# Small steps of the hybrid layers change places in a two-block fp32 transformer kernel

### Which function is being tuned?

```python
def hybrid_layer(x, w_in, w_out, ...):
    proj = x @ w_in                     # 1024 x 3864
    (rq, rk, rv, rg, nq, nkc, nvc, nks, nvs, nkw, nvw, ng, ngl, lx, lg) = jnp.split(proj, IN_SPLIT_POINTS, axis=-1)
    y_ret = retention(rq, rk, rv) * jax.nn.silu(rg)
    y_nsa = nsa(nq, nkc, nvc, nks, nvs, nkw, nvw, ngl, cmp_pos, cmp_w) * jax.nn.silu(ng)
    y_lru = rg_lru(lx, conv_w, conv_b, w_a, b_a, w_x, b_x, lam) * jax.nn.silu(lg)
    y = jnp.concatenate([y_ret, y_nsa, y_lru], axis=-1) @ w_out
    return layer_norm(DEEPNORM_ALPHA * x + y, ln_g, ln_b)

# inside nsa: a compressed branch beside the selected and the window branch
    kc = blocks(k_c + pos) @ cmp_w[0]   # 15 compressed rows of 64, same for vc
    p_c = masked_softmax(q @ kc.T, m_c)
    o_c = p_c @ vc
# inside rg_lru: constants of the recurrence from lam
    log_a = -LRU_C * r * jax.nn.softplus(-lam)
```

### What was edited?

No instruction is added or taken away. Per layer: on TensorE one dense step moves from before the compression (unit 0) to unit 1, between that unit's transposes and its output; the transposes of the compressed weights move from the end of unit 5 to right behind unit 6's weight transposes. On VectorE the copy of the compressed rows moves from unit 1 to unit 0, ahead of a split, and the first half of the gate's product into unit 14. On ScalarE the copy of the transposed compressed weights moves ahead of unit 6's softmaxes, and a split goes from unit 12 to 13, followed by the gate's first half. In layer 0 alone the parameters of the recurrence move from unit 6 to unit 2 on VectorE, with a wait for their DMA, and their exponential on ScalarE to the front of unit 2.

```diff
-        AHEAD_B = [3, 0] + [3, 3] * 4 + [2, 2] * 2 + [1, 1]
+        AHEAD_B = [2, 1] + [3, 3] * 4 + [2, 2] * 2 + [1, 1]
...
# TensorE
-                small = {7: lambda: lru_gates(l), 9: ...
+                small = {6: lambda: compressed_transposes(l), 7: lambda: lru_gates(l), 9: ...
                 late = {0: lambda: compress(l), 1: lambda: compressed_operands(l), 2: lambda: compressed_scores(l),
-                        5: lambda: compressed_transposes(l), 7: lambda: compressed_output(l, 0), 8: ...
+                        7: lambda: compressed_output(l, 0), 8: ...
...
# ScalarE
-                def hook6():
+                def front6():
                     act.wait_ge(cmp_t, l + 1)
                     act.activation(cmp_PT, ps7[:, 0:256], ACT.Copy).then_inc(cmp_pt, 1)
+
+                def hook6():
                     splits(b + 2, 1)
+
+                def front2():
                     if l == 0:
                         lru_exponentials()
...
+                def hook13():
+                    splits(b + 4, 0)
+                    take(b + 4, 0)
+
...
-                              12: lambda: splits(b + 4, 0), 14: hook14}, front={8: front8})
-                take(b + 4, 0)
+                              13: hook13, 14: hook14}, front={2: front2, 6: front6, 8: front8})
...
# VectorE
             def lru_params():
+                dve.wait_ge(lru_in, 16 * 2)
...
                 def hook2():
                     compressed_operands(l)
+                    if l == 0:
+                        lru_params()
                     splits(b + 1, 1)
...
                     rotate()
-                    if l == 0:
-                        lru_params()
...
                 def hook14():
+                    take(b + 4, 0)
                     mixed_lo(l, 0)
                     lru_operand(l)
 
-                units(l, 16, {0: lambda: splits(b + 1, 0), 1: lambda: compressed_rows(l), 2: hook2, ...
+                def hook0():
+                    compressed_rows(l)
+                    splits(b + 1, 0)
+
+                units(l, 16, {0: hook0, 2: hook2, ...
-                take(b + 4, 0)
```

More of the change, by code:

```diff
@@ L1285, in hybrid @@
                 ahead(3)
-                small = {7: lambda: lru_gates(l), 9: lambda: retention_scores(l, (0, 1)), 10: lambda: retention_scores(l, (2, 3)),
+                small = {6: lambda: compressed_transposes(l), 7: lambda: lru_gates(l), 9: lambda: retention_scores(l, (0, 1)), 10: lambda: retention_scores(l, (2, 3)),
                          11: lambda: retention_output(l)}
                 late = {0: lambda: compress(l), 1: lambda: compressed_operands(l), 2: lambda: compressed_scores(l),
-                        5: lambda: compressed_transposes(l), 7: lambda: compressed_output(l, 0), 8: lambda: retention_transposes(l),
+                        7: lambda: compressed_output(l, 0), 8: lambda: retention_transposes(l),
                         10: lambda: compressed_output(l, 1), 14: lambda: retained_acts(l)}
@@ L2413, in hook14 @@
                 def hook14():
+                    take(b + 4, 0)
                     mixed_lo(l, 0)
                     lru_operand(l)
-                units(l, 16, {0: lambda: splits(b + 1, 0), 1: lambda: compressed_rows(l), 2: hook2, 3: hook3, 4: lambda: splits(b + 2, 0),
+                def hook0():
+                    compressed_rows(l)
+                    splits(b + 1, 0)
+                units(l, 16, {0: hook0, 2: hook2, 3: hook3, 4: lambda: splits(b + 2, 0),
                               5: hook5, 6: hook6, 7: lambda: splits(b + 2, 1), 8: hook8, 9: hook9,
                               10: hook10, 11: hook11, 12: lambda: retention_norm(l), 13: lambda: splits(b + 4, 0), 14: hook14})
-                take(b + 4, 0)
                 gated_output(l, 0)
```

### Where does the old version spend its time?

The page is one execution under the profiler, slowest core; times in us unless marked ns, Lnnn a source line. Parts: engine busy times, 40 slices in busy tenths (PEclk is TensorE's granted clock), DMA queues, the critical chain, the costliest instruction groups (busy, mean ns, idle before and its releaser), DMA issues.

```text
span 924.7 us, 13991 instructions
## 1 busy us (share of the span) xinstructions
PE 903.6 (98%) x5688; PEld 772.9 (84%) x5688; DVE 625.0 (68%) x1081; ACT 487.6 (53%) x732; POOL 38.3 (4%) x66
## 2 busy tenths in 40 slices
PE   9999999999999999998999999999999999999998
PEld 7987788887788888766999988888777799998886
DVE  5469978678888897775666653447678586665441
ACT  5545645646655754554555543336577465554330
POOL 2400010000000001010000000000001000000000
PEclk9999999999999999999999999999999999999999
DMA  8842354642245559460466555665464256655540
GB/s 301 302 146 91 93 192 131 220 134 104 93 137 160 178 208 273 160 159 1 148 206 193 184 182 186 205 200 187 169 181 148 92 188 193 198 195 184 182 159 23
DMA packets 79199, 154.58 MB, mean 167 GB/s; under 512 B 5543, under 2 KB 7879, under 8 KB 79136
## 3 DMA queue, kind: packets, MB, share of 16 engines
q1 hardware_dynamic: 75120, 142.81, 47.2%
q0 software_dynamic: 3872, 10.81, 4.5%
q10 hardware_dynamic: 144, 0.07, 0.0%
HBM read 152.57 MB, written 1.11 MB: 166 GB/s over the span
## 4 chain that ended last, share of the span: by engine, by line
PE 70%; DVE 17%; ACT 7%; issue 4%; DMA 2%; SPq 0%; DVEq 0%; ACTq 0%
PE ps L723 14%; PE ps L725 13%; PE ps L724 13%; PE ps L754 7%; PE ps L755 7%; PE ps L756 7%; DVE w_lo L1826 6%; ACT w_hi L1346 2%; DMA w_raw<-in_a_w_qkv 1%; PE ps L1028 1%; DVE area L2177 1%; DVE area L2317 1%; DVE area L2099 1%; ACT y_tok L1477 1%; PE ps_mid L1203 1%
## 5 line engine op out<-in xcount | busy, mean ns | idle before, releaser
L1826 DVE TENSOR_TENSOR w_lo<-w_raw,w_hi 128x2048 fp32r<-128x2048 f32 (+1 forms) x134 | 302.2, 2261 | 175.9 <-ACT w_hi L1346 175.8
L1346 ACT ACTIVATE w_hi<-w_raw 128x2048 fp32r<-128x2048 f32 (+1 forms) x134 | 252.8, 1890 | 200.1 <-PE ps L725 147.5
L723 PE MATMUL ps<-w_hi,act_hi 128*128 128x512 f32 (+1 forms) x456 | 182.0, 399 | 1.4 <-ACT area L1364 0.8
L725 PE MATMUL ps<-w_hi,act_lo 128*128 128x512 f32 (+1 forms) x456 | 175.0, 384 | 0.0
L724 PE MATMUL ps<-w_lo,act_hi 128*128 128x512 f32 (+1 forms) x456 | 174.6, 383 | 0.0
L723 PE MATMUL ps<-w_hi,hid 128*128 128x512 f32 x296 | 116.1, 392 | 0.5 <-DVE area L1877 0.5
L725 PE MATMUL ps<-w_hi,hid 128*128 128x512 f32 x296 | 115.3, 389 | 0.0
L724 PE MATMUL ps<-w_lo,hid 128*128 128x512 f32 x296 | 115.2, 389 | 0.0
L754 PE MATMUL ps<-act_hi,w_hi 128*128 128x256 f32 x384 | 110.7, 288 | 0.4 <-DVE act_lo L2021 0.4
L755 PE MATMUL ps<-act_lo,w_hi 128*128 128x256 f32 x384 | 107.6, 280 | 0.0
L756 PE MATMUL ps<-act_hi,w_lo 128*128 128x256 f32 x384 | 107.5, 280 | 0.0
(11 more groups left out here) (356 smaller groups left out, 1231.6 us busy)
## 6 DMA issues: line engine op xcount, KB each, us to landing
w_raw<-in_ffn_w SPq DMA_DIRECT2D x64, 1024.0 KB, 5.3
w_raw<-in_w_in SPq DMA_DIRECT2D x22, 1024.0 KB, 5.5
w_raw<-in_a_w_qkv SPq DMA_DIRECT2D x18, 1024.0 KB, 5.1
w_raw<-in_b_w_qkv SPq DMA_DIRECT2D x12, 1024.0 KB, 5.1
w_raw<-in_w_out SPq DMA_DIRECT2D x8, 1024.0 KB, 5.0
w_raw<-in_b_w_o SPq DMA_DIRECT2D x4, 1024.0 KB, 5.0
w_raw<-in_w_in SPq DMA_DIRECT2D x8, 256.0 KB, 5.5
w_raw<-in_w_in SPq DMA_DIRECT2D x4, 512.0 KB, 3.6
```

What stands on the lines that cost most here:

```text
L723: pe.matmul(o, ah, wh, start=first, stop=False)
L725: mm = pe.matmul(o, al, wh, start=False, stop=last)
L1346: act.activation(w_hi[:, c % RING, :, 0:n], w_raw[:, c % RAW, :, 0:n], ACT.Copy).then_inc(w_hi_done, 1)
L1826: dve.tensor_tensor(lo, w_raw[:, c % RAW, :, 0:n], hi.bitcast(F), ALU.subtract).then_inc(w_lo_done, 1)
```

### How fast was the old version?

| | before |
|---|---|
| median of 3 runs | 926.95 us |
| the profiled execution | 926.48 us, span 924.7 us |
| granted clock of TensorE, mean | 0.998 |
| PE busy (matmul) | 903.6 us, 98% |
| VectorE (DVE) busy | 625.0 us, 68% |
| ScalarE (ACT) busy | 487.6 us, 53% |
| DMA, mean | 167 GB/s |

### Faster or slower?

Run time went down by 0.73%.

The changed kernel takes 919.58 us (median of 4 runs, 919.1 to 920.18) beside 927.0 us for the kernel before: ratio 0.9927, 95% interval 0.9911 to 0.9943. The forecast was 921.3 us, 919.4 to 923.9.

The account below looks back on a forecast made before the run. TensorE, busy 98% of the span, was taken to bound the kernel: 7.4 us of stops minus about 1.5 is 5.9, worth 5.7, giving 921.3 us, 8 in 10 between 919.4 and 923.9.

Parts of the forecast that it names:

- the short stops that TensorE made at small steps of the two hybrid layers: TensorE's listed waits in the hybrid layers, 4.2 us in layer 0 and 3.2 in layer 1, taken to go one by one.
- about 1.5 that would come back elsewhere: Stops of about 0.6 us in layer 0 and 0.4 in layer 1, plus a few tenths for delayed retained parts.
- VectorE's idle times could hold the compressed rows and the recurrence parameters: Rows copied into 3.56 us idle before a split; parameters, 3.6 us, into a 3.91 us idle stretch, removing the L1221 and L896 stops.
- a rest of 0.6 us at the transposes of these weights: Layer 0: TensorE, some 1.6 us earlier, meets the compressed weights' transposes at about 82.2 while VectorE's weights end at 82.9.
- the way to a slower kernel: ScalarE, stopped in units 2 and 13, releases copies over 2 us late in both layers, ending at 929; slower: 0.03.
- a stop of ScalarE at the gate's half in unit 13: Half of the slower case: ScalarE stops there and releases its copies for TensorE over 2 us late in both layers.
- 0.4 us would come back in layer 1: A stop of about 0.4 us said to remain in layer 1 at the compressed weights' transposes, as 0.6 in layer 0.
- the 1.0 forecast for the two layers: The stops said to remain at the compressed weights' transposes: about 0.6 us in layer 0 and 0.4 in layer 1.
- forecast of 5.7 us: Whole gain: 7.4 us of stops minus about 1.5 is 5.9, worth 5.7 after the odd tenth lost.
- the half microsecond kept for retained parts that early takes would delay: Part of the about 1.5 us deducted: early takes may delay the retained parts by a few tenths.

Follow-up runs that it names:

- the second trace of the changed kernel: The changed kernel itself measured once more, nothing put back, beside the kernel before: 918.52 us beside 925.79, ratio 0.9928.

### Why was the prediction right?

The forecast was 921.3 us, 919.4 to 923.9, for a kernel of 926.95, from one argument: TensorE is busy nearly all the time, the change adds and removes no work, so it is worth the short stops that TensorE made at small steps of the two hybrid layers, 7.4 us of them (the rows add up to 7.3), less about 1.5 that would come back elsewhere. The kernel takes 919.58 us, 7.4 less than the 927.0 measured beside it (ratio 0.9927, 0.9911 to 0.9943). That is 0.2 us inside the fast end of the range.

Two words are needed: a unit is one head of one attention branch, 16 in a layer; a split is the rounding of a chunk of weights into a high part by ScalarE and a low part by VectorE. The compressed rows and weights are small steps of one attention branch.

The main cause is what was named: TensorE's stops in the hybrid layers went. The waits of 0.2 us and more between 50 and 135 us and between 195 and 275 us fell from 7.3 to 1.2 us, and the time in which TensorE had no matmul in work fell by 6.7 us of a span shorter by 6.8, at the same busy time of TensorE and ScalarE and 0.7 us less of VectorE. No single move carries it. Put back one at a time, they cost, by stops and positions in the traces: the compressed rows copied behind a split again 2.2 us, the compressed weights' transposes and their copy 2.0, ScalarE's last split and the gate's half 1.2, the dense step 0.7, the recurrence parameters 0.7. These make 6.8 us; between executions of the same mean granted clock, few of each, the same five make 7.3, beside a gain of 7.3 in that measurement (918.52 beside 925.79). The medians of all executions make 14.9: there the lower clock of some executions is counted too. The Trainium skill, "Perfetto Trace Analysis", section "Optimization Strategies", advises, where the matmul engine idles for others, to work on the engines that block it; the traces agree here, with 6.7 us of idle time removed by order alone.

Point by point:

- That VectorE's idle times could hold the compressed rows and the recurrence parameters was right. The idle stretch of 3.91 us before a split became 0.66, and the stops for the rows (0.9 and 1.1 us) and for VectorE's copy ahead of the retention scores (1.1 us) are not in the list any more.
- That some of it would come back in layer 0 was right in its size, roughly, and wrong in its reason. I took VectorE's gapless run from its split at 69.95 us to the compressed weights at 82.9 as fixed in time, and put a rest of 0.6 us at the transposes of these weights. That step failed: the run begins when ScalarE's split releases it, and it moves forward with TensorE unless ScalarE is held up. Counted from unit 0's transposes, VectorE's split and its compressed weights come 1.85 us earlier than before in layer 1 (13.29 us for 15.14, and 25.85 for 27.70), but 0.14 us earlier in layer 0 (14.74 for 14.88, and 27.30 for 27.44). What held layer 0 is ScalarE's wait of 1.23 us for the parameters in unit 2: it shifts ScalarE's split, with that VectorE's split and scores, with these ScalarE's softmaxes, and so the copy that the output of unit 5 waits for, 1.18 us, two steps ahead of the place I named. With the parameters put back into unit 6, VectorE's split came, counted the same way, 1.65 us earlier than before the change, the copy 1.4 us earlier than in the changed kernel, and this stop was gone.
- That wait of ScalarE stood in the forecast only as half of the way to a slower kernel, at over 2 us and in both layers; it is 1.23 us, in layer 0 alone, where the parameters are computed. The other half, a stop of ScalarE at the gate's half in unit 13, did not happen: in layer 0 that copy starts at 120.71 us with no idle time before it.
- That 0.4 us would come back in layer 1 was wrong, by the same step: nothing did. So the 1.18 us that came back lie near the 1.0 forecast for the two layers by luck.
- Missed, as a gain: the recurrence's gates waited 0.3 us in each layer for ScalarE's copy of the compressed weights. The list of TensorE's waits does not show it, since its weight load stood there as "issue". The copy ahead of the softmaxes removed it; with the transposes and the copy put back, the 0.63 us from unit 7's transposes to the gates returned, for 0.33.
- Missed, as a loss: of the 0.69 us that the later split saves at unit 13, about 0.3 is lost again in each layer at unit 14, whose weights VectorE scales no earlier.

So the forecast of 5.7 us was 1.1 short of the two profiled executions (6.8) and 1.7 short of the medians (7.4). The gain and the loss that were missed, about 0.6 us each over the two layers, cancel, and what came back is within 0.2 us of the forecast. The rest is mainly the half microsecond kept for retained parts that early takes would delay, of which the traces show under 0.1 us a layer (unit 14 to 15 in 2.26 us, before 2.19), and some tenths that no run names. The 0.6 us between the profiled pair and the medians lie within the interval of the ratio (about 1.5 us on either side).

That the stops of a list must not simply be added was shown twice. With the dense step put back the first stop of 0.67 us returned in both layers, but layer 0 took no longer, for its later stop shrank from 1.18 to 0.53 us. With the rows put back, stops of 0.9 and 1.1 us came back as 1.6 and 1.8.

### What carries over to other kernels?

Where one engine is busy 98% of the span, list its waits, and for each ask which instruction of the other engine stands ahead of the awaited one without needing to; a copy of half a microsecond behind a split of 2.3 us cost 2.2 us here, the most of the five parts by stops. A stop is a meeting of two schedules: before adding up stops, follow the other engines to the next meeting, ask what each of them is itself waiting for, and go through every wait that the moved step brings with it (here 1.23 us on ScalarE, which came out as 1.18 us of TensorE's time 14 us later). And look beside the list of waits at the gaps between starts, for a wait put down to "issue" can hide one that order removes.

### What did the runs show of the hardware that was not expected?

Longer stops of TensorE in the hybrid layers were followed by a stretch at a lower granted clock in the traces of two kernels. Stretch, its length, busy us of PE, PEld, DVE, ACT and POOL with their instructions, granted clock, DMA share and GB/s, with the recurrence parameters put back into unit 6, where TensorE stopped from 97.2 to 99.1 us:

```profile
93.00:97.00 4.00, 4.00 (x25) 3.33 (x23) 4.00 (x11) 2.01 (x7) 0.00 (x0) 1.00 0.17 12
97.00:99.10 2.10, 0.20 (x3) 0.04 (x1) 2.03 (x7) 2.10 (x7) 0.00 (x0) 1.00 0.92 328
99.10:101.00 1.90, 1.90 (x10) 1.57 (x11) 1.59 (x5) 1.90 (x3) 0.00 (x0) 0.59 0.42 164
101.00:103.00 2.00, 2.00 (x6) 1.58 (x5) 2.00 (x2) 1.02 (x2) 0.00 (x0) 0.53 0.02 4
103.00:107.00 4.00, 4.00 (x32) 2.93 (x31) 2.43 (x13) 0.81 (x2) 0.00 (x0) 1.00 0.73 220
```

The clock was 2.4 GHz up to the stop, 1.2 GHz for most of the 3.9 us behind it, and 2.4 GHz again. Unit 9 to unit 10 took 9.55 us against 6.05 in the second trace of the changed kernel: 1.9 for the stop and 1.6 more. With the compressed rows copied behind the split again, the same followed both stops: that of 1.6 us in layer 0 (0.77 from 65.5 to 68 us and 0.72 to 72 us) and that of 1.8 us in layer 1 (0.75 from 205.6 to 208 us and 0.73 to 212 us). In that trace the two layers lost 5.4 us against the changed kernel, of which 2.2 are stops. After the stops of 1.1 us before the change and of 1.18 after it, the clock stayed at 1.00. The Trainium skill, "TensorE: Matmul & The Clock Gate", section "What's actually happening", says that the engine's default state is throttled and activity releases it; the trace agrees in the direction, a fall behind a stop, 1.00 to 0.59.

The same stops do not bring it each time. In the window attention the first trace of the changed kernel has a stop of 1.25 us up to 422.7 us, with shorter ones before it, and behind it 0.73 from 422 to 424 us and 0.50 to 426 us; the second trace has the same stops, the last of 1.26 us, and stays at 1.00. And with the rows put back one fall (0.62 and 0.53 from 22 to 26 us) had no wait in the list before it, only small products of 33 rows by 8 and 16 columns, which in the changed kernel's trace stand at the same place at a clock of 1.00. Of eleven executions of the kernel with the rows put back, 4 had a mean clock of 1.000 and 3 one of 0.993, at medians of 920.96 and 927.16 us. So part of what a longer stop costs comes behind it, and not each time.
